# Recurrent stages: reciprocal root mean square by Sqrt on ScalarE and a reciprocal on VectorE, in place of Ln and Exp on ScalarE

### What does this kernel compute?

```python
def _rmsnorm(x, g):
    xf = x.astype(jnp.float32)
    y = xf * lax.rsqrt(jnp.mean(xf * xf, axis=-1, keepdims=True) + EPS)
    return (y * g.astype(jnp.float32)).astype(x.dtype)

# x (2, 8192, 1024); one layer
hn = _rmsnorm(x, norm_mix)
x_lru, gate, q, k, v = jnp.split(hn @ w_in, 5, axis=-1)          # 512 wide each
# _rg_lru
xc = causal_depthwise_conv(x_lru, conv_w, width=4) + conv_b
r = sigmoid(block_diagonal(xc, gate_a_w) + gate_a_b)
i = sigmoid(block_diagonal(xc, gate_x_w) + gate_x_b)
log_a = -8.0 * r * softplus(-lru_lambda)
a = exp(log_a); b = sqrt(max(-expm1(2 * log_a), 0)) * i * xc
h = associative_scan(h[t] = a[t] * h[t-1] + b[t])
y_a = h * gelu(gate)
y = concat(_rmsnorm(y_a, norm_grp_a), _rmsnorm(chunk_attention(q, k, v), norm_grp_b))
x = x + y @ w_out
x = x + memory_cross_attention(...)     # later stages, not touched
x = x + peer(...)                       # 16384 experts, not touched
return _rmsnorm(x, norm_final)
```

### Which lines change?

The Ln pass becomes a Sqrt pass of the same shape, and the Exp pass on ScalarE becomes a reciprocal of the same shape on VectorE. This holds for `rb` of the prefix stage (128x1024), and for `rb` and `rg` of the own stage (128x512). The reciprocal stands in VectorE's order ahead of the steps that use it. All else stays.

```diff
--- before.py
+++ after.py
@@ -346,11 +346,7 @@
                         act.wait_ge(S["SS"], 4 * b + 4)
                         if b >= 1:
                             act.wait_ge(S["rb"], b)
-                        act.activation(out=rl[:], in_=pss[:], func=AF.Ln, bias=cst[:, 0:1], scale=1.0).then_inc(S["rbl"], 1)
-                        if b >= 1:
-                            act.wait_ge(S["ev"], 4 * b)
-                        act.wait_ge(S["rbl"], b + 1)
-                        act.activation(out=rb[:], in_=rl[:], func=AF.Exp, scale=-0.5).then_inc(S["rb"], 1)
+                        act.activation(out=rl[:], in_=pss[:], func=AF.Sqrt, bias=cst[:, 0:1], scale=1.0).then_inc(S["rbl"], 1)
                         if b >= 1:
                             roots(b - 1)
                         for cc in range(4):
@@ -437,6 +433,10 @@
                                           op0=ALU.mult).then_inc(S["dg"], 1)
                     dve.memset(xl[:, :, 0:3], 0.0)
                     for b in range(NPB):
+                        dve.wait_ge(S["rbl"], b + 1)
+                        if b >= 1:
+                            dve.wait_ge(S["ev"], 4 * b)
+                        dve.reciprocal(out=rb[:], in_=rl[:]).then_inc(S["rb"], 1)
                         for cc in range(4):
                             k = 4 * b + cc
                             ev(b, cc)
@@ -584,25 +584,17 @@
                     N(NB - 1)
 
                 def act_o():
-                    def ln_x(b):
+                    def root_x(b):
                         act.wait_ge(S["oSS"], 4 * b + 4)
                         if b >= 1:
                             act.wait_ge(S["orb"], b)
-                        act.activation(out=rl[:], in_=pss[:], func=AF.Ln, bias=cst[:, 0:1], scale=1.0).then_inc(S["orl"], 1)
-
-                    def exp_x(b):
-                        act.wait_ge(S["orl"], b + 1)
-                        if b >= 1:
-                            act.wait_ge(S["ohT"], 8 * b)
-                        act.activation(out=rb[:], in_=rl[:], func=AF.Exp, scale=-0.5).then_inc(S["orb"], 1)
+                        act.activation(out=rl[:], in_=pss[:], func=AF.Sqrt, bias=cst[:, 0:1], scale=1.0).then_inc(S["orl"], 1)
 
                     def norm_y(b):
                         act.wait_ge(S["oPN"], b)
                         if b >= 2:
                             act.wait_ge(S["oyan"], 4 * (b - 1))
-                        act.activation(out=rg[:], in_=slot("N", b)[:], func=AF.Ln, bias=cst[:, 0:1], scale=1.0).then_inc(S["orn"], 1)
-                        act.wait_ge(S["orn"], b)
-                        act.activation(out=rg[:], in_=rg[:], func=AF.Exp, scale=-0.5).then_inc(S["org"], 1)
+                        act.activation(out=rg[:], in_=slot("N", b)[:], func=AF.Sqrt, bias=cst[:, 0:1], scale=1.0).then_inc(S["orn"], 1)
 
                     def query(b, m):
                         k = 4 * (b - 1) + m
@@ -632,8 +624,7 @@
                         act.activation(out=a[:, m, :], in_=tr[k % 2][:], func=AF.Exp, bias=cL[:, m:m + 1], scale=cL[:, m:m + 1]
                                        ).then_inc(S["aa"], 1)
 
-                    ln_x(0)
-                    exp_x(0)
+                    root_x(0)
                     for b in range(NB):
                         if b >= 1:
                             for m in range(4):
@@ -652,8 +643,7 @@
                         if b >= 2:
                             norm_y(b - 1)
                         if b + 1 < NB:
-                            ln_x(b + 1)
-                            exp_x(b + 1)
+                            root_x(b + 1)
                         for m in range(4):
                             k = 4 * b + m
                             act.wait_ge(S["oK"], k + 1)
@@ -674,6 +664,10 @@
                         dve.tensor_tensor(out=sqx[q % 2][:], in0=v, in1=v, op=ALU.mult).then_inc(S["osq"], 1)
 
                     def normed(b):
+                        dve.wait_ge(S["orl"], b + 1)
+                        if b >= 1:
+                            dve.wait_ge(S["ohT"], 8 * b)
+                        dve.reciprocal(out=rb[:], in_=rl[:]).then_inc(S["orb"], 1)
                         dve.wait_ge(S["orb"], b + 1)
                         for kc in range(8):
                             if b >= 2 and kc == 0:
@@ -737,6 +731,8 @@
                         dve.tensor_tensor(out=sqa[:, m, :], in0=ya[:, m, :], in1=ya[:, m, :], op=ALU.mult).then_inc(S["osqa"], 1)
 
                     def norm_y(b):
+                        dve.wait_ge(S["orn"], b)
+                        dve.reciprocal(out=rg[:], in_=rg[:]).then_inc(S["org"], 1)
                         dve.wait_ge(S["org"], b)
                         for m in range(4):
                             dve.scalar_tensor_tensor(out=yan[:, m, (b - 1) * 512:b * 512], in0=ya[:, m, :],
```

### What does the profiler show before the change?

The page is one execution under the profiler, slowest core; times in us unless marked ns, Lnnn a source line. Parts: engine busy times, 40 slices in busy tenths (PEclk is TensorE's granted clock), DMA queues, the critical chain, the costliest instruction groups (busy, mean ns, idle before and its releaser), DMA issues.

```text
span 3972.2 us, 52480 instructions; the slowest of 8 cores (3942.7 to 3972.2 us)
## 1 busy us (share of the span) xinstructions
PE 3059.3 (77%) x15568; PEld 1518.1 (38%) x15568; DVE 2254.9 (57%) x6257; ACT 1351.4 (34%) x2291; POOL 69.9 (2%) x137
## 2 busy tenths in 40 slices
PE   4555288277666346316999999999999999999999
PEld 1112033133334123114444564444654445644444
DVE  2444445245543224898777874778856778733333
ACT  2434245244433224125222443223434224431112
POOL 0000000000000000000000000000000000000000
PEclk8767689657678668655999999999999999999999
DMA  6766010646978773203445656455666446575653
GB/s 102 96 87 93 11 32 12 115 93 134 143 128 127 130 131 112 76 22 159 165 160 169 208 207 232 166 170 177 216 226 209 165 160 213 201 261 174 206 182 141
DMA packets 182355, 576.75 MB, mean 145 GB/s; under 512 B 26432, under 2 KB 92352, under 8 KB 172736
## 3 DMA queue, kind: packets, MB, share of 16 engines
q1 hardware_dynamic: 165088, 379.20, 29.1%
q0 software_dynamic: 16992, 194.19, 25.3%
HBM read 582.98 MB, written 163.58 MB: 188 GB/s over the span
## 4 chain that ended last, share of the span: by engine, by line
PE 58%; DVE 17%; issue 9%; DMA 8%; ACT 5%; another core or an unknown queue 2%; DVEq 1%; SPq 0%; ACTq 0%; POOL 0%; POOLq 0%
PE ps_pO L156 20%; PE ps_pA L156 19%; PE ps_pX L1579 5%; DMA sb_cxt<-x 4%; PE ps_ppr L156 3%; PE ps_pX L156 2%; PE ps_bpX L156 2%; PE ps_opr L156 2%; DVE sb_phh L425 1%; DMA x<-sb_cxt 1%; DVE sb_eq L1805 1%; PE ps_bpT L905 1%; DVE sb_eq L1802 1%; DVE sb_rig L1833 1%
## 5 line engine op out<-in xcount | busy, mean ns | idle before, releaser
L156 PE MATMUL ps_pO<-sb_vt,sb_gw 128*128 128x512 bf16 x4096 | 974.5, 381 | 27.6 <-DVE sb_gw L1886 14.9
L156 PE MATMUL ps_pA<-sb_hf,sb_ut 128*128 128x512 bf16 x4096 | 973.1, 381 | 2.5 <-ACT sb_ge L1660 2.5
L1660 ACT ACTIVATE sb_ge<-ps_pA 128x512 bf16<-128x512 f32 x512 | 305.5, 597 | 1199.2 <-PE ps_pA L156 1135.8
L156 PEld LDWEIGHTS ps_pO<-sb_vt,sb_gw 128*128 128x128 bf16 x4096 | 403.7, 99 | 492.9 <-issue 39.9
L156 PEld LDWEIGHTS ps_pA<-sb_hf,sb_ut 128*128 128x128 bf16 x4096 | 405.1, 99 | 467.8 <-issue 10.0
L1869 DVE TENSOR_TENSOR sb_acc<-ps_pO,sb_acc 128x512 f32<-128x512 f32 x512 | 353.5, 690 | 330.0 <-PE ps_pO L156 312.0
L1886 DVE TENSOR_TENSOR sb_gw<-sb_ge,sb_wsl 128x512 bf16<-128x512 bf16 x512 | 215.5, 421 | 359.3 <-ACT sb_ge L1660 312.6
L1651 ACT ACTIVATE sb_Wst<-ps_pX 128x512 bf16<-128x512 f32 x512 | 274.6, 597 | 191.1 <-PE ps_pX L1579 190.5
L1579 PE MATMUL ps_pX<-sb_rig,sb_ohj 128*128 128x128 bf16 x2048 | 279.8, 295 | 44.4 <-DVE sb_rig L1836 44.2
L1579 PEld LDWEIGHTS ps_pX<-sb_rig,sb_ohj 128*128 128x128 bf16 x2048 | 229.1, 118 | 102.0 <-issue 56.9
L954 ACT ACTIVATE sb_bP<-sb_bSn,sb_bnm 128x640 bf16<-128x640 f32 x128 | 105.8, 826 | 263.0 <-DVE sb_bnm L983 195.2
(11 more groups left out here) (255 smaller groups left out, 3298.4 us busy)
## 6 DMA issues: line engine op xcount, KB each, us to landing
sb_ut<-ub SPq DMA_DIRECT2D x256, 512.0 KB, 4.5
sb_vt<-vb SPq DMA_DIRECT2D x64, 2048.0 KB, 9.4
wd_d<-sb_Wst POOLq DMA_DIRECT2D x32, 2048.0 KB, 7.9
sb_wsl<-wd_d SPq DMA_DIRECT2D x64, 1024.0 KB, 8.5
ub<-uT POOLq DMA_DIRECT2D x16, 2048.0 KB, 23.7
vb<-ev POOLq DMA_DIRECT2D x16, 2048.0 KB, 23.1
sb_xTp<-xTp POOLq DMA_DIRECT2D x6, 2048.0 KB, 17.2
sb_bxt<-xown SPq DMA_DIRECT2D x16, 512.0 KB, 17.8
```

Source lines behind the costliest of these rows:

```text
L156: m = pe.matmul(out_ap, lhsT=l, rhs=r, start=(i == 0), stop=(i == n - 1))
L1660: act.activation(out=ge[n % 2][:], in_=pA[n % 3][:], func=AF.Gelu_apprx_tanh).then_inc(S["ge"], 1)
```

### How fast was the old version?

| what | before |
|---|---|
| median of 3 runs | 3982.37 us (3981.64 to 4105.09) |
| the profiled execution | 3973.86 us, span 3972.2 us |
| TensorE busy | 3059.3 us (77%) |
| VectorE busy | 2254.9 us (57%) |
| ScalarE busy | 1351.4 us (34%) |
| 0 to 470 us (prefix stage) | TensorE 222.9, VectorE 191.4, ScalarE 171.0 us busy |
| 470 to 730 us (own stage) | TensorE 196.1, VectorE 135.1, ScalarE 124.2 us busy |
| granted TensorE clock of the cores | 0.856 to 0.860 |

### What was predicted before the run?

Both recurrent stages were taken as bound by a chain through VectorE. About 18 us in the prefix plus 23 us in the own part made 41 us, 1.0%, giving 4023 us, range 4008 to 4046.

### What happened to the run time?

The kernel now needs 1.0% more time.

The change made the kernel slower by 1.05%: the ratio to the kernel before is 1.0105, with a 95% interval of 1.0073 to 1.0138. (The median of all its runs, 4082.61 us, also holds executions in which the cores of one die had a lower granted clock; the ratio leaves these out.) The profiled execution took 4016.27 us.

The account below looks back on a forecast made before the run.

Parts of the forecast that it names:

- Price of the reciprocal: VectorE in both recurrent stages: about 6.5 ns an element and 0.14 us fixed, so 6.8 us for 1024 elements, 3.5 for 512.
- What of it lies on the path: Prefix block boundaries: first scaling starts 4.5 us later; net 3.3 us for each of five blocks, first block under 1 us.
- All of the table load comes back: Prefix, ahead of the decay roots: the 1.28 us load goes, inside a VectorE wait of 1.54 us, and counts fully as gain.
- prefix sum: Prefix stage: longer reciprocal path less the saved table loads, over all blocks, about 18 us slower.
- credit of 6.4 us: Prefix stage: gain from five root table loads that go, 1.28 us each.
- Which loads go: Both recurrent stages: six table loads go, five ahead of prefix roots, one in the own stage's first block; no others.
- Own stage: Own part: 3.5 us reciprocals replace 0.63 us Exps, paired ones run without overlap at 6.4 us together; 22.7 us slower.
- Later stages unchanged: Stages after the own part: they start later and stay as they are.
- The strongest way to the other side: Wide reciprocal costs like any other pass, 1.2 us for 1024 elements; only six table loads count, 3975 us; no separate chance.

### Why was the prediction right, and which of its steps was not?

The prediction had 4023 us, 41 us or 1.0% more than before. The ratio of 1.0105 is 42 us.

The main cause of the slowdown is the length of the reciprocal on VectorE: 6.55 us for 1024 elements and 3.35 us for 512, in a place where VectorE's chain decides. With each reciprocal replaced by a product of the same shape in the same place, the kernel was not slower but 0.24% faster than before (ratio 0.9976), while with the reciprocals it is 1.05% slower.

**Price of the reciprocal: right.** The prediction drew a line through two tiny reciprocals (193 ns for 8 elements, 167 ns for 4) and estimated 6.8 and 3.5 us. The trace shows 6.55 and 3.35 us.

**What of it lies on the path: right for the boundary of a block.** In the prefix stage the scale row had been ready before the first projection, so part of each reciprocal would fill a wait, and 4.5 us of it would count. The distance from the last scaling of one block to the first of the next grew from 24.97 to 29.45 us after the third block, that is by 4.48, and by 4.4 to 4.7 us in all but the first, where it grew by 5.4 us. The first block was to become under 1 us longer, and its last scaling came 0.7 us later. The prefix stage as a whole came out 16.7 us longer (mean of the cores), for a predicted 18.

**"All of the table load comes back": wrong as a step.** The prediction took 1.28 us off each of five prefix blocks, since the change removes a table load on which VectorE had waited. At its place it did: from the first to the second scaling of a block, 10.08 us became 8.80 us. But when that load alone was put back into the changed kernel, with all values unchanged, the distance rose to 10.08 us again, and the last scaling came only 1.2 us later (448.5 against 447.3 us), not 6.4. That is hardly more than the 1.0 us by which two kernels with the same prefix code differ. Blocks kept their 75.1 us, and in them TensorE ran the same matmuls at a granted clock of 0.75 instead of 0.70. So in the changed kernel the load was worth next to nothing in the end.

That the prefix sum still came out near is luck. With the load put back, the reciprocals made the stage 17.9 us longer (448.5 against 430.6 us), where the prediction's terms without its credit of 6.4 us come to about 24. So the stage lost some 6 us less to the reciprocals than predicted, and got some 5 us less for the loads. The boundaries did grow as predicted, but with the load in place each block after the first became 0.9 to 1.4 us shorter from its first to its last scaling. The two terms can't be priced one by one either: without the long reciprocals, the kernel with products gained 13.1 us in this stage. The recorded matmuls of the stage took 230.4 us in sum both before and after the change (mean of the cores), so in total the clock took or gave nothing; what it did on the path this sum doesn't tell.

The Trainium skill, "ScalarE: Activation LUTs", section "What ACT_TABLE_LOAD costs", gives about 1283 ns for the load and about 1380 ns for a drain with it. The trace has 1283 ns for each load here, and the step got shorter by 1.28 us, so this case shows the load and not the drain as a gain. Its section "Table sets: the hidden batching unit" says that Ln and Exp share one set; the trace agrees, with no load between the two passes before the change.

**Which loads go: two missed.** The prediction counted six loads fewer. The traces have four fewer on each core, since a new one stands ahead of the first Sqrt of the prefix stage and another ahead of the first Exp of the attention stage, each 1.28 us. Neither shows as a loss beyond the forecast: the first block stayed under its 1 us, and from the first bias pass to the end it is 3160 us before and after.

**Own stage: mechanism right, 1.7 us too small.** The prediction had 22.7 us, and the stage became 24.4 us longer (318.7 instead of 294.3 us). The first block gave 1.4 us (1.5 predicted), and the second and third together 2.8 us (2.7 predicted, with one reciprocal hidden behind projections). The second reciprocal of a pair gave 3.5 us as predicted. The first of each pair, and the lone ones of the output norm, gave 3.1 to 3.6 us each where 2.8 were predicted. The traces show where the excess lies, and it is a wait for TensorE that the prediction left at nothing. In three blocks 0.4 to 0.5 us arises before the output norm is reached, where VectorE copies the third projection of the block and waits for TensorE to make it; the reciprocal behind it then gives 2.7 us (means of the cores). On core 6 the 8 matmuls of one such wait took 3.18 instead of 2.92 us. At the last norm, TensorE's 4 matmuls for the mean square took 1.86 instead of 1.38 us on that core, after a wait of 5.70 instead of 2.96 us. With products in place of the reciprocals the stage was 2.5 us longer than before, so some 22 of its 24.4 us are the length of the reciprocals and the rest is their place.

**Later stages unchanged: right.** The first bias pass of the attention stage starts 41.8 us later, and the spans are 42.0 us longer (means of the cores).

**The strongest way to the other side** was that a wide reciprocal costs like any other pass, which would have given 3975 us, 0.19% less than before. The product in its place is that case, and it measured 0.24% less. That branch was priced rightly, though by luck again. The prefix stage gained 13.1 us instead of 6.4 in it, with TensorE at 0.78 instead of 0.69 of its clock in the block that was looked at. In its profiled execution the own stage took 2.5 us more than before, and the stages from the first bias pass on, which the edit doesn't touch, 14 us more.

**What stays open.** Why TensorE is granted its full clock earlier in some of these kernels isn't settled. The values aren't needed for it: it happened with unchanged values too (the load alone put back). In the kernel with products the values differ, and a part played by them is not excluded. Also, from the first bias pass to the end, stages that no experiment touches took 3160 us before and after the change, but 3162 to 3174 us in the traces of four other kernels. Whole times of two such kernels can therefore differ by some 0.35% with no cause in the edit. With the prefix stage alone changed, this is 7.7 us of a lengthening of 22.5 us. And with the own stage alone changed the kernel was 0.86% slower (0.62 to 1.09%), some 34 us, where the traces give that stage 24.4 us of the whole change; the difference isn't explained.

### What carries over to other kernels?

Price a reciprocal on VectorE by its own rate, here 6.25 ns an element against 1.2 ns for a product. To move one of many columns onto the engine whose chain decides costs more than the ScalarE pass of 1 us that it saves. Two tiny reciprocals in the same trace gave its length to within 5%. And a table load that goes need not be worth its 1.28 us: here the block behind it kept its length, with TensorE at another granted clock. Check the length of the whole block, not the wait that vanished, and ask which loads the change adds elsewhere.

### What did the runs show of the hardware?

- A reciprocal on VectorE takes 6553 ns for 128x1024 and 3350 ns for 128x512 (f32): 6.25 ns an element and 0.15 us fixed. The product of two f32 operands of 128x1024 takes 1226 ns.
- The same 128 or so matmuls of a prefix block took 34.0, 36.4, 37.1 and 37.1 us in four kernels that differ in what VectorE and ScalarE do between them, at granted clocks of 0.78, 0.75, 0.70 and 0.69. A load of 1.28 us put back left the block at 75.10 us.
- After a wait of 5.00 us, 16 matmuls of TensorE that had taken 3.62 us took 6.10 us.
- A table load of ScalarE takes 1283 ns, every time on every core.
